# Ones times ones on TensorE in a load wait, and six output blocks scaled on ScalarE and GpSimd

**Profiler page.** One profiled execution on the slowest core, in us unless ns is written; L12 is line 12 of the kernel. 1 busy time (PEld: TensorE's weight loads), 2 busy tenths in 40 slices (PEclk: granted clock), 3 DMA queues, 4 the chain that ended last, 5 costly groups with the idle time before them and its releaser, 6 DMA issues.

```text
span 1295.9 us, 21767 instructions; the slowest of 8 cores (1293.8 to 1295.9 us)
## 1 busy us (share of the span) xinstructions
PE 1236.4 (95%) x7481; PEld 662.2 (51%) x7481; DVE 771.3 (60%) x1482; ACT 584.1 (45%) x1084; POOL 138.5 (11%) x169
## 2 busy tenths in 40 slices
PE   2689999999999999999999999999999999999995
PEld 0345565555555555545444455554555555454543
DVE  3488775544455454569777768754545455454577
ACT  3367543333333333377444666433333333333474
POOL 2100000000000000055221230000000000000060
PEclk9799999999999999999999999999999999999997
DMA  9999586535253433311100035420303031200025
GB/s 199 215 215 171 90 121 102 95 61 89 51 95 58 73 66 66 66 33 34 33 1 1 1 65 97 100 47 19 66 1 66 1 65 31 35 2 1 1 88 190
DMA packets 20842, 91.08 MB, mean 70 GB/s; under 512 B 2768, under 2 KB 7168, under 8 KB 12656
## 3 DMA queue, kind: packets, MB, share of 16 engines
q0 software_dynamic: 11552, 76.26, 33.3%
q1 hardware_dynamic: 9184, 13.43, 3.5%
HBM read 145.43 MB, written 11.01 MB: 121 GB/s over the span
## 4 chain that ended last, share of the span: by engine, by line
PE 89%; DVE 3%; DMA 3%; issue 2%; ACT 1%; POOL 1%; DVEq 0%; ACTq 0%; POOLq 0%
PE ps L1019 36%; PE ps L1045 35%; PE ps L1288 5%; PE ps L1201 4%; PE ps L1171 3%; DMA ring<-w_pack 3%; PE ps L858 2%; PE ps L652 1%; PE ps L595 1%; PE ps L1203 1%; DVE hT_sb L721 1%; DVE xT_sb L1327 1%; DVE hT_sb L708 1%; PE ps L1254 1%; DVE xT_sb L755 1%
## 5 line engine op out<-in xcount | busy, mean ns | idle before, releaser
L755 DVE SCALAR_TENSOR_TENSOR xT_sb<-ps,modT,xT_sb 128x384 f32<-128x384 f32 (+3 forms) x728 | 458.2, 637 | 426.0 <-PE ps L1045 379.5
L1019 PE MATMUL ps<-hT_sb,ring 128*128 128x384 bf16 (+2 forms) x2592 | 522.1, 346 | 2.8 <-ACT hT_sb L718 2.5
L1045 PE MATMUL ps<-arena,ring 128*128 128x384 bf16 (+3 forms) x2624 | 522.3, 343 | 1.7 <-DVE xT_sb L755 1.6
L1025 ACT ACTIVATE arena<-ps 128x384 bf16<-128x384 f32 (+3 forms) x324 | 170.0, 527 | 490.8 <-PE ps L1019 490.8
L1045 PEld LDWEIGHTS ps<-arena,ring 128*128 128x128 bf16 x2624 | 253.7, 98 | 218.2 <-issue 3.2
L1019 PEld LDWEIGHTS ps<-hT_sb,ring 128*128 128x128 bf16 x2592 | 251.4, 98 | 220.6 <-issue 5.1
L1027 ACT ACTIVATE arena<-arena 128x384 bf16<-128x384 bf16 (+3 forms) x324 | 181.2, 562 | 27.2
L570 POOL DMA_DIRECT2D ring<-w_pack x62 | 33.3, 538 | 850.0 <-PE ps L595 336.3
L644 POOL TENSOR_TENSOR sq<-sq 128x512 f32<-128x512 f32 (+3 forms) x77 | 88.7, 1152 | 181.6 <-ACT sq L640 175.7
L640 ACT ACTIVATE sq<-xT_sb 128x512 f32<-128x512 f32 (+1 forms) x88 | 50.3, 579 | 47.0 <-DVE xT_sb L755 31.8
L649 ACT ACTIVATE sq<-xT_sb 128x384 bf16<-128x384 f32 (+3 forms) x128 | 57.9, 500 | 22.2 <-DVE xT_sb L755 15.2
(11 more groups left out here) (103 smaller groups left out, 533.0 us busy)
## 6 DMA issues: line engine op xcount, KB each, us to landing
ring<-w_pack POOLq DMA_DIRECT2D x62, 1024.0 KB, 10.3
xT_sb<-x_pack POOLq DMA_DIRECT2D x3, 1536.0 KB, 39.1
xT_sb<-x_pack POOLq DMA_DIRECT2D x2, 2048.0 KB, 35.1
y_pack<-xT_sb SPq DMA_DIRECT2D x8, 512.0 KB, 2.8
y_pack<-xT_sb SPq DMA_DIRECT2D x8, 384.0 KB, 3.0
ring<-w_pool POOLq DMA_DIRECT2D x1, 1024.0 KB, 33.3
y_pack<-xT_sb SPq DMA_DIRECT2D x4, 256.0 KB, 2.9
arena<-sp_pack POOLq DMA_DIRECT2D x1, 736.0 KB, 17.1
```

The lines of the kernel that those rows point to most:

```text
L755: nodes.append(S.op("dve", lambda e: e.scalar_tensor_tensor(out=xs, in0=P_(v)[:, 0:n], scalar=mcol(l, vG, dco), in1=xs, op0=ALU.mult, op1= ...
L1019: mms = [(lambda e, dc=dc: e.matmul(P_(v)[:, 0:n], pv(key, 512)[:, dc, fc * 128:(fc + 1) * 128], hT.ap()[:, dc, c0:c0 + n], start=(dc == 0 ...
L1025: ev = S.op("act", lambda e: e.activation(out=av, in_=P_(v)[:, 0:n], func=AF.Relu), reads=[(v.key, 0, 1)], writes=ak, cost=c_act(n), vbs=[v])
L1045: mms.append((lambda e, fc=fc, av=av: e.matmul(P_(v)[:, 0:w], pv(key, 1024)[:, fc, dco * 128:(dco + 1) * 128], av, start=(fc == 0), stop=( ...
```

**Timings so far.**

| what | value |
| --- | --- |
| time, median of 3 runs | 1296.83 us (1296.55 to 1297.41) |
| profiled execution, its own time | 1297.52 us |
| its span (slowest of 8 cores; all: 1293.8 to 1295.9) | 1295.9 us |
| busy: TensorE / VectorE / ScalarE / GpSimd | 95% / 60% / 45% / 11% |
| chain that ended last: TensorE / VectorE / DMA | 89% / 3% / 3% of the span |
| granted TensorE clock, 50 to 55 us, and 60 to 80 us | 0.98, and 1.00 of full speed |
| TensorE busy, 50 to 60 us | 10.00 us of 10 |
| GpSimd additions of squares (L644), x77 | 88.7 us, mean 1152 ns |
| VectorE busy, 1270 to 1290 us | 20.00 us of 20 |

**Computes.**

```python
def rms_norm(x, g):
    xf = x.astype(jnp.float32)
    y = xf * lax.rsqrt(jnp.mean(xf * xf, axis=-1, keepdims=True) + EPS)
    return (y * g.astype(jnp.float32)).astype(x.dtype)

def ada_modulation(c, w_ada, b_ada):
    m = jax.nn.silu(c) @ w_ada + b_ada
    return jnp.split(m[:, None, :], 6, axis=-1)

def channel_mlp(h, w1, w2):
    a = jax.nn.relu(h @ w1)
    return (a * a) @ w2

for i in range(DEPTH):                       # DEPTH = 2, in trunk()
    sh1, sc1, g1, sh2, sc2, g2 = ada_modulation(c, w_ada[i], b_ada[i])
    h = modulate(x, norm_g[i, 0], sh1, sc1)
    y = pool_mixer(h, ...) if i % 2 == 0 else sgu_mixer(h, ...)
    x = x + g1 * y
    x = x + g2 * channel_mlp(modulate(x, norm_g[i, 1], sh2, sc2), w1[i], w2[i])
return rms_norm(x, final_g), ...             # 1024 channels, 2048 + 128 tokens a core
```

**Change tried.**

`keep_busy(32)` puts 32 matmuls of ones by ones, 512 columns each, into a PSUM bank that nobody reads, behind the second modulation piece in TensorE's order. In `final`, channel blocks 6 and 7 of group 2 and 4 to 7 of group 0 are multiplied by the gain on ScalarE and then by the factor on GpSimd, from a copy of the factor in SBUF. The other blocks of all groups read the factor from PSUM. Group 2's squares are now added up by eight TensorE matmuls instead of on GpSimd. In the last step of the last MLP block, group 0's second matmuls come all before group 3's first ones, not woven with them.

```diff
-    def stats(t0, n, own=False, summed=False):
+    def stats(t0, n, own=False, summed=False, bank=None, both=False):
...
-        if summed:
+        if summed if bank is None else bank:
...
             S.evac(ch, ev)
+            if both:
+                ri = rsi[0]
+                rsi[0] = 1 - ri
+                ro, rk = rstd[ri].ap()[:, 0:n], [(("rstd", ri), 0, 512)]
+                ev.glue = S.op("act", lambda e: e.activation(out=ro, in_=P_(v)[:, 0:n], func=AF.Exp, scale=-0.5),
+                               reads=RK, writes=rk, cost=c_act(n), vbs=[v], table="ln")
+                ev = ev.glue
             ev.glue = S.op("act", lambda e: e.activation(out=P_(v)[:, 0:n], in_=P_(v)[:, 0:n], func=AF.Exp, scale=-0.5),
                            reads=RK, writes=RK, cost=c_act(n), vbs=[v], table="ln")
+            if both:
+                return (Bank(v, 0, n), RK), (Fixed(ro), rk)
             return Bank(v, 0, n), RK
...
+    def keep_busy(k):
+
+        v = S.vb("ps")
+        S.chain([(lambda e, v=v: e.matmul(P_(v), ones.ap(), bcast(ones.ap(), [0, 4], [1, 128]), start=True, stop=True),
+                  [("ones", 0, 1)], 512) for _ in range(k)], v)
...
+    S.base, S.earliest = 31.0, 31.0
+    keep_busy(32)
+    S.earliest = 0.0
     for a, b in ((4, 32.0), (5, 36.0), (8, 57.0), (9, 63.0), (6, 70.0), (7, 77.0)):
...
-                weave(m1, pend)
+                if l == 1 and b == 7 and g == 3:
+                    for f in pend + m1:
+                        f()
+                else:
+                    weave(m1, pend)
...
+    SHARE = {2: (6, 7), 0: (4, 5, 6, 7)}
+
     def final(g, off=0, nn=None, own=False):
...
-        R, RK = stats(t0, n, own, summed=nn is None and g != 0)
+        share = SHARE.get(g, ()) if nn is None else ()
+        if share:
+            (R, RK), (Rp, RPK) = stats(t0, n, summed=False, bank=True, both=True)
+        else:
+            R, RK = stats(t0, n, own, summed=nn is None and g in (4, 1), bank=True)
...
+                if dc in share:
+                    S.base = S.clk + 20.0
+                    S.op("act", lambda e, xs=xs, dc=dc: e.activation(out=xs, in_=xs, func=AF.Identity, scale=vcol(VFG + dc)),
+                         reads=xk + VR, writes=xk, cost=c_act(n) + 0.05)
+                    S.op("pool", lambda e, xs=xs: e.tensor_tensor(out=xs, in0=xs, in1=Rp.ap(), op=ALU.mult), reads=xk + RPK, writes=xk, cost=c_pool(n))
+                    S.base = S.clk + 30.0
+                    continue
```

More of the change, by code:

```diff
@@ L1326, in final @@
                 xs = xT.ap()[:, dc, t0:t0 + n]
+                xk = XK(t0, t0 + n, [dc])
+                if dc in share:
[5 more added lines that the diff above has]
+                    continue
                 S.op("dve", lambda e, xs=xs, dc=dc: e.scalar_tensor_tensor(out=xs, in0=xs, scalar=vcol(VFG + dc), in1=R.ap(), op0=ALU.mult, op1=ALU.mult),
-                     reads=XK(t0, t0 + n, [dc]) + RK + VR, writes=XK(t0, t0 + n, [dc]), cost=c_stt(n), vbs=R.vbs)
+                     reads=xk + RK + VR, writes=xk, cost=c_stt(n), vbs=R.vbs)
             oo = 8 * t0 + d * n
```

**After the run.** Run time stayed within half a per cent, down by 0.27%.

| what | before | after |
| --- | --- | --- |
| time, median of 10 runs each | 1296.93 us | 1293.62 us |
| ratio, 95% interval | | 0.9973 (0.9962 to 0.9984) |
| profiled execution, its own time | 1297.52 us | 1293.89 us |
| span of the slowest core; range of the eight | 1295.9 us; 1293.8 to 1295.9 | 1292.4 us; 1289.2 to 1292.4 |
| busy: TensorE / VectorE / ScalarE / GpSimd | 95 / 60 / 45 / 11% | 96 / 59 / 45 / 11% |

The kernel is 3.3 us faster. Two of the ten runs before and three after were in a slower state of the chip; the ratio is that of the others. The slowest core of the profile is core 5 before and core 3 after.

The account below looks back on a forecast made before the run. TensorE's wait and half clock were taken to bound the head, VectorE the tail: 1296.8 less 1.2 less 2.3 is 1293.3 us; predicted 1293.5 us, range 1291.0 to 1296.8 us.

Parts of the forecast that it names:

- its two terms: 1.2 us off at the head, where TensorE waits, and 2.3 us net off at the tail, where VectorE is the bound.
- the start: TensorE's 9.2 us wait for the third modulation piece: filled with 32 matmuls so the clock is full, 1.2 us saved.
- the tail: Last norm: six blocks, 3.5 us, leave VectorE, which then ends near 1287.5 us; 2.3 us net.
- friction: In the tail: an allowance within the 2.3 us net gain, beside VectorE ending near 1287.5 us.
- the earlier scaling: Tail: third group's sums of squares go back to TensorE, 1.6 us more matmuls, its scaling begins some microseconds earlier.
- The first half of the step: Head: the 32 matmuls fill TensorE's wait, end near 45 us, and the clock is full when the third piece lands.
- 4 us of ones at half clock: Head: about the first 4 us of the 32 matmuls run at half clock, the rest at full clock.
- The second half: After the head: 1.2 us is kept, as TensorE has no gap after 50 us and bounds the chain until 70 us.
- the VectorE stretch behind 70 us: After TensorE's chain of waits ends at 70 us: some of the head's 1.2 us may be lost there.
- The strongest case against: Head: the 32 matmuls at half clock end near 50 us, later steps move up to 5 us: 1300 us; slower 0.07.

Follow-up runs that it names:

- the ones and the short loads: Kernel before, with the 32 matmuls of ones and only the first quarter of two modulation pieces loaded ahead of the first MLP weights: 1296.21 us, ratio 0.9994.

**Why the prediction was right, and what its two terms really were.**

The prediction took 1.2 us off at the start and 2.3 us in the tail, 1293.3 us in all, and said 1293.5 us. Measured were 1293.62 us, 3.3 us below before (ratio 0.9973, 0.9962 to 0.9984). The sum is so close by luck: the tail was taken too small and the start too large, and the two errors cancel.

1. **The main cause is the tail, and it was undersized.** With the tail's part alone, without the matmuls of ones, the kernel took 1294.85 us against 1298.05 us, ratio 0.9976 (0.9967 to 0.9985): 3.2 us, or 2.8 us on the mean span of all cores, against the 2.3 us forecast. From the gating mixer's first matmul to the end the trace shows 698.1 us in place of 701.1 us. That VectorE sets the end there was read rightly: its last run of operations still goes on without a pause from 1279.99 us to 1286.85 us, while its last factor is ready at 1283.55 us. Counted from the gating mixer, VectorE's last operation comes 2.6 us earlier (692.3 in place of 694.9 us), just as the forecast had it (1287.5 in place of 1290.13 us). The forecast then took 0.3 us off for friction. None came; instead the time from VectorE's end to the end of the span shrank from 5.8 to 5.5 us, which the forecast did not count.

2. **A bound was overlooked: the stores.** With the six blocks on ScalarE and GpSimd alone, VectorE's last operation came 3.0 us earlier, but the span shrank by only 1.8 us, to 1296.04 us against 1298.05 us in time. In every profile the span ends 5.0 us after SyncE begins to issue the last store. That issue begins 2.0 us after VectorE's end with the six blocks alone, 0.8 us after it before the change, and 0.5 us after it in the changed kernel. With the six blocks alone the DMA engines were full from 1282 us until past 1290 us, at 316 to 368 GB/s, and SyncE's single issues grew to 1.1 us; but a full DMA is not enough to tell, since it was full before the change as well. In the full change this does not bite, because less is left to store at the end. Group 2, now summed on TensorE, has its last block scaled 678.0 us after the gating mixer's first matmul, with the six blocks alone 684.9 us. From 686 us after that matmul on, 2.6 MB of stores remain, against 3.3 MB (rate times length of the stretch, on core 0 of each). That the stores bind is read from the traces; no run changed them alone. The new sums and order, with the factors in PSUM but without the six blocks, were worth 1.4 us of mean span; what each of them gives was not tried. The prediction had named the earlier scaling, but counted it only as a help to VectorE. The Trainium skill, "DMA: Bandwidth & Descriptors", section Bandwidth, gives about 358 GB/s as what one core gets from HBM when both cores of a pair stream. The trace comes near that: with a DMA share of 0.99 to 1.02 the changed kernel's stores move 369, 356, 344 and, at the very end, 306 GB/s.

3. **The start was oversized.** The forecast took 1.2 us, because TensorE ran without a gap for a while behind the wait. With the matmuls of ones alone the kernel took 1297.85 us against 1298.05 us, ratio 0.9997 (0.9987 to 1.0007). The first half of the step was right: the ones take 9.77 us on core 3, end about as the piece lands (they held it up by 0.6 and 0.9 us on two of eight cores), and on seven cores the second token group of the first mixer starts 8.43 us after the third piece instead of 10.15 us on the mean. The forecast's 4 us of ones at half clock were 5.5 us on core 3. The second half failed: with the ones alone, on six of eight cores 2.0 to 2.8 us were lost again before the gating mixer. TensorE reaches the first MLP matmul earlier and waits there up to 4.1 us for weights that queue behind a full DMA and land no sooner, and the clock falls to half in that wait. The prediction had suspected the VectorE stretch behind 70 us instead. When these weights landed early, because only a quarter of two pieces ahead of them was loaded, the ones did shorten the way to the gating mixer, by 1.1 us on the mean of the cores, and no core lost anything behind the first mixer.

4. **The time is the slowest core's.** The ones hold the clock through the first mixer on most cores, not on all: it fell back on one core of eight in the profile of the change, on one with the ones alone, and on three with the ones and the short loads. Such a core nearly keeps the old start (9.9 us in place of 10.15 us). With the weights early the mean span fell by 1.2 us and the slowest core's by only 0.4 us, and in the profile the three slowest cores are the three on which the clock fell. In the changed kernel's own profile the slowest core is the one on which the clock fell, too; but it is also the one whose third piece started last and whose last stretch was 0.8 us longer.

5. **The strongest case against did not come.** The ones were feared to run at half clock and to hold up the third piece until 50 us; they ended near 44 us.

The share of the start in these 3.3 us is not known closely. It is 0.2 us when tried alone on one chip, and 3.3 less 2.9 us, about 0.4 us, by difference in the main comparison. On the mean of the cores the start did better there: from the third piece to the gating mixer it is 548.7 us in place of 549.8 us, 1.0 us less, with one profile of each. In that pair the MLP weights land 0.5 us sooner behind the third piece with the ones than without (44.1 and 44.6 us), on the chip where the ones were tried alone no sooner (45.3 us). The third piece's matmuls start at 42.3 to 46.1 us in the profiles here, by core and chip, which is more than the gain itself.

The Trainium skill, "TensorE: Matmul & The Clock Gate", section "HAM oscillation — how this bites in real kernels", says that a wait for a load between groups of matmuls drops the array to its lower clock, so that the next group starts slow. The trace agrees: behind the 3.97 us wait for the MLP weights the granted clock was 0.50 from 92 to 94 us, and sixteen matmuls took 4.44 us in place of 3.2 us. Not every wait did it: behind one of 2.62 us on another core the clock stayed full.

**What to carry to other kernels.**

Warming TensorE during one load pays only as far as the next load allows: if the DMA is full, look where TensorE will wait next, and whether that wait cools it again. At the end of a kernel, taking work from the busiest engine pays until the stores bind, so look at how long after the last computation the last store is issued, and let the earliest finished part leave early. Where the metric is the slowest of several cores, a gain that most cores get and one does not is hardly a gain.

**What the runs showed of the hardware.**

- TensorE was busy for all of 40 to 45 us on core 3 at a granted clock of 1.00, and yet the clock was 0.68 from 45 to 50 us, with four matmuls of 384 columns in 1.42 us. Of the 24 cores profiled with the ones, five show this: on them the second token group of the first mixer starts 9.9 us after the third piece instead of 8.43 us. Why on these is open.
- The granted clock of a row can miss a drop: on core 0 before the change the rows show 1.00 from 45 to 50 us, while four matmuls of 384 columns took 1.44 us, as at half speed. The durations of matmuls of one shape are the safer reading.
- A DMA share near 1 says nothing of the rate: loads moved 161 GB/s at a share of 1.01 from 70 to 80 us, and 358 GB/s at 1.02 from 92 to 94 us (core 0, with the ones alone).
- The span ends 5.0 us after SyncE begins to issue the last store, on every core of the eight profiles (4.97 to 4.98 us).
- GpSimd's products of 512 and 384 columns took 1.26 and 0.97 us each (2.52 us for two, 3.88 us for four).
